# Reordering the turns of memory attention, the dt start and the group-norm rows in a decoder-layer kernel

## The diff under test

Four things are reordered; the arithmetic stays the same. In the mixer `pe_grow` stands behind 6 of 8 slices of a tile and no longer behind 5. At the start, the bias of dt (ScalarE), the rates exp(a_log) and their diagonal (ScalarE, VectorE) are computed within the first norm, the transposes of dt stand ahead of input tile 1, and VectorE's first convolution stands inside the dt chain. In memory attention the turn of prompt block 2 stands behind the first half of the next head's second query tile. In the last head, the places of the query halves are taken by four quarters (two slices each) of the first gate tile, which is left out of `pe_merge`.

```diff
--- before.py
+++ after.py
@@ -346,10 +346,14 @@
                         act_row(act, k)
                 act.wait_ge(mean_ready, at["mean"] + 1)
                 act.activation(rs[:], mean[:], ACT.Sqrt).then_inc(root_ready, 1)
+                if rows:
+                    act_dt_rates(act)
                 if more:
                     act_copied(act, 0)
                 if hi is not None:
                     for k in range(KT):
+                        if rows and k == 2:
+                            act_dt_bias(act)
                         if more and k == second:
                             act_copied(act, 1)
                         act.wait_ge(t_ready, t_count(k))
@@ -416,6 +420,8 @@
                 for k in range(KT):
                     if more and k == second:
                         dve_scaled(dve, 1)
+                    if rows and k == 3:
+                        dve_dt_rates(dve)
                     if hi is not None and k >= 3:
                         dve.wait_ge(*low[k - 3])
                     dve.scalar_tensor_tensor(two(dst[:, k if hi is None else k % 3, :]), two(src[:, k, :]), weight(k),
@@ -672,12 +678,13 @@
                 for k in range(N_GRP):
                     tile = MIXER_AT[ahead_tile(G, k)]
                     if k < 2 and G + k:
-                        pe_dense(pe, tile, xn_hi, xn_lo, part=(0, 5))
+                        at = 6 if k == 0 else 5
+                        pe_dense(pe, tile, xn_hi, xn_lo, part=(0, at))
                         if k == 0:
                             pe_grow(pe, G - 1)
                         else:
                             pe_past(pe, G)
-                        pe_dense(pe, tile, xn_hi, xn_lo, part=(5, KT))
+                        pe_dense(pe, tile, xn_hi, xn_lo, part=(at, KT))
                     else:
                         pe_dense(pe, tile, xn_hi, xn_lo)
                     if k >= 2:
@@ -756,7 +763,9 @@
             tl = cols(flat(tails), tix * n_tail, n_tail)
             sample = by_seq(rows[:, 1, SEQ - HALF:HALF])
             seqs = by_seq(cb[:, PBUF:CW])
-            act.activation(cb[:, PAD:PAD + HALF], rows[:, 0, 0:HALF], ACT.Copy)
+            ins = act.activation(cb[:, PAD:PAD + HALF], rows[:, 0, 0:HALF], ACT.Copy)
+            if n == 0:
+                ins.then_inc(norm_sems[6], 1)
             act.activation(cb[:, PAD + HALF:PBUF], rows[:, 1, 0:SEQ - HALF], ACT.Copy)
             act.activation(seqs[:, :, 0:PAD], by_seq(cols(fea, tix * (NB * PAD) + FEA["hist"][0], NB * PAD)), ACT.Copy)
             act.activation(by_seq(tl[:, PAD:n_tail]), sample[:, :, DT - PAD:DT], ACT.Copy)
@@ -1067,12 +1076,13 @@
             norm1.pe_spread(pe)
             pe_dense(pe, first, y_hi, y_lo, ready=rows_ready, part=(6, KT))
             pe_dense(pe, MIXER_AT["in", 0, 0], y_hi, y_lo)
-            pe_dense(pe, MIXER_AT["in", 0, 1], xn_hi, xn_lo, ready=norm1.ready)
             pe.wait_ge(dt_f, 1)
+            pe.wait_ge(dt_n, 1)
             for c in range(CH + 1):
                 tr = pe.transpose(psA[:, c * HEADS:(c + 1) * HEADS], dtx[:, c * P:(c + 1) * P],
                                   cst[0:HEADS, CST["ident"][0]:CST["ident"][0] + HEADS])
             pe.matmul(psA[:, W5:W5 + HEADS], cst[0:HEADS, CST["ones"][0]:CST["ones"][0] + P], a_diag, start=True, stop=True).then_inc(dt_t, 1)
+            pe_dense(pe, MIXER_AT["in", 0, 1], xn_hi, xn_lo, ready=norm1.ready)
             for u in range(2, 4):
                 pe_dense(pe, MIXER_AT["in", 0, u], xn_hi, xn_lo)
             pe.wait_ge(dt_tokd, 1)
@@ -1090,15 +1100,25 @@
             for u in range(4, N_GRP):
                 pe_dense(pe, MIXER_AT["in", 0, u], xn_hi, xn_lo)
 
+        def act_dt_rates(act):
+            act.wait_ge(fea_in, 16)
+            act.activation(acol[:], f_("alog", p=HEADS), ACT.Exp).then_inc(a_neg, 1)
+
+        def act_dt_bias(act):
+            act.wait_ge(norm_sems[5], norm1.at["t"] + 1)
+            act.activation(dtx[:, 0:T], norm1.scaled[0:HEADS, 0, :], ACT.Identity, bias=f_("dtb", p=HEADS)).then_inc(dt_f, 1)
+
+        def dve_dt_rates(dve):
+            dve.memset(cbuf[:, :, 0:PAD], 0.0)
+            dve.memset(dtx[:, T:(CH + 1) * P], 0.0)
+            dve.wait_ge(a_neg, 1)
+            chains["dve"](dve.tensor_scalar(acol[:], acol[:], -1.0, None, ALU.mult))
+            dve.tensor_scalar(a_diag, cst[0:HEADS, CST["ident"][0]:CST["ident"][0] + HEADS], acol[:], None, ALU.mult).then_inc(dt_n, 1)
+
         def act_dt(act):
             act_state_in(act, 0)
-            act.wait_ge(fea_in, 16)
-            act.wait_ge(norm_sems[5], norm1.at["t"] + 1)
-            act.activation(dtx[:, 0:T], norm1.scaled[0:HEADS, 0, :], ACT.Identity, bias=f_("dtb", p=HEADS)).then_inc(norm_sems[6], 1)
-            act.activation(acol[:], f_("alog", p=HEADS), ACT.Exp).then_inc(a_neg, 1)
-            act.wait_ge(dt_f, 1)
             act_conv(act, 0, 0)
-            act.wait_ge(dt_n, 1)
+            act.wait_ge(dt_n, 2)
             act.activation(dte, dtn, ACT.Exp).then_inc(dt_e, 1)
             act.wait_ge(dt_u, 1)
             act.activation(dtl, dtu, ACT.Ln).then_inc(dt_l, 1)
@@ -1135,17 +1155,13 @@
             link = chains["dve"]
             tt = lambda o, a, b, op: link(dve.tensor_tensor(o, a, b, op))
             ts = lambda o, a, s, op: link(dve.tensor_scalar(o, a, s, None, op))
-            dve.memset(cbuf[:, :, 0:PAD], 0.0)
-            dve.memset(dtx[:, T:(CH + 1) * P], 0.0)
-            dve.wait_ge(a_neg, 1)
-            link(dve.tensor_scalar(acol[:], acol[:], -1.0, None, ALU.mult))
-            dve.tensor_scalar(a_diag, cst[0:HEADS, CST["ident"][0]:CST["ident"][0] + HEADS], acol[:], None, ALU.mult).then_inc(dt_f, 1)
             dve.wait_ge(dt_t, 1)
             link(dve.tensor_copy(turned, psA[:, 0:W5 + HEADS]))
             dve.scalar_tensor_tensor(dtn, dtc, -1.0, dtc, ALU.mult, ALU.min).then_inc(dt_n, 1)
             link(dve.tensor_scalar(relu, dtc, 0.0, None, ALU.max))
             dve.wait_ge(dt_e, 1)
             dve.tensor_scalar(dtu, dte, 1.0, None, ALU.add).then_inc(dt_u, 1)
+            dve_conv(dve, link, 0, 0)
             dve.wait_ge(dt_u, 1)
             dve.wait_ge(dt_l, 1)
             ts(dtu, dtu, 1.0, ALU.subtract)
@@ -1163,7 +1179,6 @@
             dve.tensor_tensor(da_b, dt_tok[0:TS, 1:2, CH, :].to_broadcast([TS, NB, HEADS]),
                               c_("same_b", TS).rearrange("p (b o) -> p b o", o=1).to_broadcast([TS, NB, HEADS]),
                               ALU.mult).then_inc(dt_tokd, 1)
-            dve_conv(dve, link, 0, 0)
             dve_conv(dve, link, 0, 1)
             dve_silu(dve, 0, 0)
             dve.wait_ge(dt_dec, 1)
@@ -2153,8 +2168,12 @@
 
         def pe_h(pe):
             def ahead(h, u, part):
+
                 if h < 4:
                     pe_dense(pe, slot(n_qm, 2 * h + u), xn_hi, xn_lo, part=part)
+                else:
+                    quarter_ = 2 * (2 * u + part[0] // (KT // 2))
+                    pe_dense(pe, slot(n_merge, 0), xn_hi, xn_lo, part=(quarter_, quarter_ + 2))
 
             pe_dense(pe, slot(n_qm, 0), xn_hi, xn_lo)
             pe_mem_turns(pe)
@@ -2174,8 +2193,8 @@
                 pe_scores_h(pe, h, 3)
                 ahead(h + 1, 0, (KT // 2, KT))
                 pe_turn_h(pe, h, "sample")
+                ahead(h + 1, 1, (0, KT // 2))
                 pe_turn_h(pe, h, 2)
-                ahead(h + 1, 1, (0, KT // 2))
                 pe_values_s(pe, h)
                 pe_turn_h(pe, h, 3)
                 ahead(h + 1, 1, (KT // 2, KT))
@@ -2304,7 +2323,8 @@
 
         def pe_merge(pe):
             for m in range(KT):
-                pe_dense(pe, slot(n_merge, 2 * m), xn_hi, xn_lo)
+                if m:
+                    pe_dense(pe, slot(n_merge, 2 * m), xn_hi, xn_lo)
                 if m == 0:
                     pe.wait_ge(h_lo, KT)
                     pe.wait_ge(h_olo, 4)
```

## The program it belongs to

```python
xn = _rmsnorm(x, lw["norm1_w"])
z, xbc, dt_raw, q, k, v, qm, gates = _split_cols(xn @ lw["w_in"], IN_SPLITS)
xbc, conv_new = _causal_dwconv(xbc, conv_buf, lw["ssd_conv_w"], lw["ssd_conv_b"])
xbc = jax.nn.silu(xbc)
dt = jax.nn.softplus(dt_raw.astype(jnp.float32) + lw["dt_bias"].astype(jnp.float32))
a = -jnp.exp(lw["a_log"].astype(jnp.float32))
y, ssm_final = _ssd_chunked(xs, dt, a, bm, cm, ssm_init, math.gcd(l, SSD_CHUNK))
...
def _gated_group_rmsnorm(y, z, w, out_dtype):
    g = y * silu(z);  g = g.reshape(*shp[:-1], SSD_GROUPS, D_INNER // SSD_GROUPS)
    g = g * lax.rsqrt(jnp.mean(g * g, axis=-1, keepdims=True) + RMS_EPS)
...
def _mem_attend(qm, mem_k, mem_v):      # 4 heads of 256
    s = jnp.einsum("blhd,bmhd->bhlm", q * MEM_HEAD_DIM ** -0.5, mem_k)
    p = jax.nn.softmax(s, axis=-1)
    out = jnp.einsum("bhlm,bmhd->blhd", p, mem_v)
...
merged = (gs[:, :, 0] * (y_ssd @ w_ssd_out) + gs[:, :, 1] * (y_att @ w_attn_out)
          + gs[:, :, 2] * (y_mem @ w_mem_out))
```

## Baseline

| | before |
|---|---|
| median of 3 | 1788.84 us (1782.74 to 1790.14) |
| profiled execution | 1780.18 us, span 1778.5 us |
| matmul engine (PE) busy | 1712.6 us, 96% |
| VectorE (DVE) busy | 963.1 us, 54% |
| ScalarE (ACT) busy | 655.9 us, 37% |
| GpSimd (POOL) busy | 979.7 us, 55% |
| share of PE in the chain that ended last | 78% |
| PE busy in 1156 to 1180 us (last head of memory attention) | 21.12 of 24.00 us |
| PE busy in 49 to 84 us (dt and first features) | 30.57 of 35.00 us |
| first gate tile of the merge starts, next tile starts | 1173.91 us, 1180.37 us |

### One profiled run, no edit

The page is one execution under the profiler, slowest core; times in us unless marked ns, Lnnn a source line. Parts: engine busy times, 40 slices in busy tenths (PEclk is TensorE's granted clock), DMA queues, the critical chain, the costliest instruction groups (busy, mean ns, idle before and its releaser), DMA issues.

```text
span 1778.5 us, 35636 instructions
## 1 busy us (share of the span) xinstructions
PE 1712.6 (96%) x13777; PEld 1584.4 (89%) x13777; DVE 963.1 (54%) x1616; ACT 655.9 (37%) x1813; POOL 979.7 (55%) x1088
## 2 busy tenths in 40 slices
PE   6899999999999999998998999999999999999997
PEld 6889888899888999886777998789999999999997
DVE  6777788742875324776664632222247651662454
ACT  3556556623565201555442113320125320330231
POOL 5544455465544467122454443336677876886775
PEclk9999999999999999999999999999999999999998
DMA  3213322323133223114895375522222222223223
GB/s 143 94 48 100 109 73 85 110 72 122 50 109 110 87 83 128 37 49 128 302 309 201 96 242 191 204 104 74 84 83 71 84 84 84 83 75 92 73 83 110
DMA packets 53607, 198.50 MB, mean 112 GB/s; under 512 B 6353, under 2 KB 7378, under 8 KB 49874
## 3 DMA queue, kind: packets, MB, share of 16 engines
q1 hardware_dynamic: 41762, 134.32, 23.9%
q10 hardware_dynamic: 7056, 46.85, 7.0%
q0 software_dynamic: 4640, 15.21, 2.5%
HBM read 180.43 MB, written 15.92 MB: 110 GB/s over the span
## 4 chain that ended last, share of the span: by engine, by line
PE 78%; DVE 8%; ACT 7%; DMA 3%; issue 3%; POOL 0%; ACTq 0%; DVEq 0%; POOLq 0%; SPq 0%
PE dps L208 34%; PE dps L213 17%; PE dps L228 12%; DVE cout L930 2%; DMA ssm_p_dram<-state 1%; PE psLE L1693 1%; DMA pages<-kv_pages_dram 1%; ACT l_exp L722 1%; ACT cs_rhs L710 1%; PE psY L1417 1%; ACT cout L771 1%; PE psY L1716 1%; PE psLE L2140 1%; PE psA L1407 1%; PE psLE L2102 1%
## 5 line engine op out<-in xcount | busy, mean ns | idle before, releaser
L2636 POOL TENSOR_TENSOR w_lo<-w_raw,w_hi 128x256 fp32r<-128x256 f32 x800 | 697.4, 903 | 16.7
L2632 POOL TENSOR_SCALAR w_hi<-w_raw 128x1024 fp32r<-128x1024 f32 x200 | 223.5, 1117 | 634.8 <-PE dps L213 363.5
L208 PE MATMUL dps<-xn_hi,w_hi 128*128 128x288 f32 x1504 | 324.9, 298 | 1.0 <-ACT fin L2496 1.0
L208 PE MATMUL dps<-xn_lo,w_hi 128*128 128x288 f32 x1504 | 324.9, 298 | 0.0
L208 PEld LDWEIGHTS dps<-xn_hi,w_hi 128*128 128x128 f32 x1504 | 247.0, 190 | 2.6 <-issue 1.2
L208 PEld LDWEIGHTS dps<-xn_lo,w_hi 128*128 128x128 f32 x1504 | 243.0, 190 | 0.0
L213 PE MATMUL dps<-xn_hi,w_lo 128*128 128x288 f32 x1504 | 215.7, 296 | 0.0
L213 PEld LDWEIGHTS dps<-xn_hi,w_lo 128*128 128x128 f32 x1504 | 205.7, 189 | 0.0
L208 PE MATMUL dps<-y_hi,w_hi 128*128 128x288 f32 x824 | 176.8, 296 | 0.5 <-POOL w_hi L2632 0.5
L208 PE MATMUL dps<-y_lo,w_hi 128*128 128x288 f32 x824 | 176.6, 296 | 0.0
L228 PE MATMUL dps<-xn_hi,w_hi 128*128 128x288 f32 x624 | 143.5, 312 | 4.3 <-DVE xn_lo L363 3.9
(11 more groups left out here) (410 smaller groups left out, 2804.4 us busy)
## 6 DMA issues: line engine op xcount, KB each, us to landing
w_raw<-wstream_dram SPq DMA_DIRECT2D x209, 512.0 KB, 3.5
pages<-kv_pages_dram SPq DMA_DIRECT2D x70, 256.0 KB, 4.0
pages<-kv_pages_dram POOLq DMA_DIRECT2D x58, 256.0 KB, 4.1
st_in<-state_t_dram ACTq DMA_DIRECT2D x8, 1024.0 KB, 4.9
ssm_s_dram<-st_in ACTq DMA_DIRECT2D x8, 1024.0 KB, 6.4
kc<-mem_kt_dram ACTq DMA_DIRECT2D x4, 2048.0 KB, 9.1
vc<-mem_v_dram ACTq DMA_DIRECT2D x3, 2048.0 KB, 7.9
w_more<-wstream_dram SPq DMA_DIRECT2D x8, 512.0 KB, 4.5
```

What stands on the lines that cost most here:

```text
L208: pe.matmul(dps[:, par, b, 0:cw], w_hi[:, par, k * P:(k + 1) * P], a[:, k, c0:c0 + cw], start=(k == 0 and j == 0), stop=False)
L2632: pool.tensor_scalar(w_hi[:, par, :], w_raw[:, par, :], 1.0, 1.0, ALU.mult, ALU.mult).then_inc(w_hi_done, 1)
L2636: ins = pool.tensor_tensor(w_lo[:, par, at], w_raw[:, par, at], w_hi[:, par, at].bitcast(F32), ALU.subtract)
```

## Expected

The matmul engine (PE), busy 96% of the span, was taken as the bound, so only its idle time could be gained. Terms of about 4, 3 and 2 us made 9, perhaps 1 more from the clock: 1779 us, range 1770 to 1788.

## On the chip

Change in run time: -0.55%.

The kernel takes 1773.29 us, the median of 16 runs (1769.56 to 1781.57), against 1782.87 us before (16 runs): ratio 0.9945, 95% interval 0.9933 to 0.9957, which is 9.8 us faster, by 7.7 to 11.9 us (the two medians differ by 9.6 us). The profiled execution took 1773.15 us, span 1771.5 us. PE is busy for 1711.6 us, 1.0 us less than before, and the span is 7.0 us shorter, so 6.0 us of the difference between the two profiled executions is idle time of PE.

What follows compares the result with a forecast made beforehand.

Steps and rivals of the forecast that it cites:

- Memory attention: Heads 0 to 2 and last head: waits of 2.6 us and gaps of 1.3 and 1.0 go, 0.9 returns; net about 4 us.
- The start: Before the gated feature's 4.4 us wait: half the first convolutions (3.7 us) moved into VectorE's idle gap; gain about 3 us.
- The rates in the norm: First norm: the moved rates cost VectorE about 1 us, 0.9 of it one instruction, outweighed by the earlier transposes.
- The clock: Perhaps 1 us more gained if the shorter stall keeps the matmul clock up.
- The group-norm rows: Mixer: one more slice of a tile, 0.8 us, covers six waits of 2.4 us; gain about 2 us.
- The way to the slower side: Seven groups: rows 0.8 us later delay VectorE and next states; 6 us lost, rest eaten, about 1791 us; slower 0.06.

## Looking back

### Why the prediction was right, and where a step was not

The forecast was 1779 us with a range of 1770 to 1788, from a sum of 9 us and perhaps one more. Measured were 1773.29 us against 1782.87 us, 9.8 us less by the ratio. The total of the sum held, in part by luck: one term gave nothing, and the others came out larger than put. The level came out 5.7 us too high because it was taken from a median of three runs before, 1788.84 us, where sixteen gave 1782.87.

**Main cause.** The kernel is faster because PE idles less at two places, the start and memory attention. With the memory-attention lines alone the kernel had a ratio of 0.9975 (0.9956 to 0.9995), 4.5 us; with everything except the move of the group-norm row it had 0.9938 (0.9914 to 0.9962), as good as the whole change's 0.9945. With the changes at the start alone the ratio was 0.9986 (0.9964 to 1.0008), which does not by itself show a gain. Added to memory attention they do show one: 1771.08 us with both, 1777.41 us with memory attention alone and 1780.50 us with the start alone, measured side by side. In the traces memory attention takes 98.2 us in all four profiled kernels that have its part and 104.0 to 104.1 us in the four that don't. At the start, positions are counted from the matmul with which PE first spreads the norm's roots over the partitions. The first state product, which is PE's first product of decays and inputs, comes 5.3 to 6.5 us earlier with the changes at the start.

The gains in the two stretches, 5.8 and 5.3 to 6.5 us, add up to more than 9.8 us. In the pair of profiles before and after, the lead at the first state product was 5.2 us (93.17 and 87.96 us), and 1.0 us was left of it at the first scores of memory attention (1076.32 and 1075.35 us). The work between these two points took 983.1 us in the profile of before, but 986.2 to 990.3 us in the seven others, among them the two that keep the old start. This points to a quick execution of before rather than to a loss by the change; the change's own share was not shown.

**Memory attention: right in mechanism, somewhat low in size.** The step said that half a tile between the sample turn and the next prompt turn takes away 2.6 us of waits, that the gate tile's quarters take away about 2.3 us in the last head, and that about 0.9 us comes back as a wait for the low half of y. In the changed kernel no wait of that kind is left at the transposes, and the new wait is 0.84 us. The waits for the last head's values, 0.6 us, went too. From the first scores to the first product with y the stage fell from 104.1 to 98.2 us, 5.8 us where 4 was said; 4.7 us of it are waits that the trace names (5.5 us before, 0.8 us after), and what closed the last 1.1 us was not traced.

**The start: the gain was there, and a little larger, but the reason was only half the reason.** The step gave the gain of 3 us to one convolution, 3.7 us of work, that moves into VectorE's idle time, and counted the earlier transposes of dt (its turn) only against what the rates cost in the norm. With that convolution put back behind the dt chain, and the earlier turn kept, the first transposes of features came 52.2 us behind the norm's spread, near the three profiles with both moves (51.2 to 52.4) and not as before (55.0). With the convolution alone moved they came after 53.2 us. So the turn by itself gives 3.3 us, the convolution by itself 2.3 us, and both 3.9 us at this point (against the mean of three profiles with the old start; profiles of one order differ by up to 1.2 us): they share a slack. VectorE's first work on the turned dt began 18.3 us behind the spread (46.50 less 28.2) where it had begun 21.2 us behind it (49.33 less 28.1). The wait that the convolution fills is not its 3.7 us: VectorE waited 1.1 us for the logarithm in the kernel before, and 1.4 us with the early turn.

What else the convolution can win by the move is speed beside GpSimd, and the dt chain loses such speed. Behind the dt chain the two convolutions took 7.31 us together; with the first moved alone they took 2.59 us each, and in the whole change 3.78 and 2.58 us. The dt chain lies beside GpSimd's work now. From its first subtraction to its last product it took 4.9 us before (52.65 to 57.58) and 8.0 us after (51.87 to 59.85). The same product of 128x160 elements takes 0.32 us in one place and 0.74 to 0.75 us in another:

```profile
55.71 0.32 DVE L1136 TENSOR_TENSOR dt_tok<-feat 128x160 f32<-128x160 f32 x1
56.07 0.33 DVE L1136 TENSOR_TENSOR dt_tok<-dt_tok,feat 128x160 f32<-128x160 f32 x1
```

These are the two of the kernel before, where GpSimd stood idle until 56.11 us, just behind the start of the second. In the changed kernel they ran at 57.45 and 58.23 us, while GpSimd was splitting a weight tile (timelines of GpSimd, first before, then after):

```profile
56.11 1.21 POOL L2632 TENSOR_SCALAR w_hi<-w_raw 128x1024 fp32r<-128x1024 f32 x1 [4.63 <-PE dps L213]
57.40 5.24 POOL L2636 TENSOR_TENSOR w_lo<-w_raw,w_hi 128x256 fp32r<-128x256 f32 x4
```

```profile
55.36 1.05 POOL L2652 TENSOR_SCALAR w_hi<-w_raw 128x1024 fp32r<-128x1024 f32 x1 [1.42 <-PE dps L213]
56.50 3.07 POOL L2656 TENSOR_TENSOR w_lo<-w_raw,w_hi 128x256 fp32r<-128x256 f32 x4
```

The Trainium skill, "SBUF — State Buffer", section "Who interferes with whom", says that a VectorE instruction with two SBUF inputs contends with a GpSimd instruction that reads SBUF. The trace agrees: the product has two such inputs, and it took 0.32 us beside an idle GpSimd and 0.75 us beside the split.

**The rates in the norm: too high.** I put 1 us on VectorE's extra work there, 0.9 of it the small product with the diagonal. It had taken 0.88 us before, beside GpSimd's work, and took 0.23 us in its new place. VectorE's part of the norm ended 18.3 us behind the spread and not 18.0, so the cost was 0.3 us.

**The clock: too low at this place, not settled for the whole kernel.** Perhaps 1 us was added for it. PE's first transposes of features are followed by a whole tile and then the first state product, with no wait between. With the granted clock at 0.83 over 80 to 100 us the profile of before took 10.1 us for this; the changed kernel took 7.4 us at 1.00. The profiles with only memory attention changed and with only the group-norm row moved have 0.87 and take 9.5 and 9.3 us; those with only the start changed and with all but the row have 1.00 and take 7.4 us. Pairs of tile matmuls began 0.48 us apart at the lower of the two levels, 1.2 GHz, and 0.26 to 0.27 us apart at 2.4 GHz. So the term is 1.9 to 2.6 us here. It is not a matter of that one wait alone: with the convolution moved alone the wait was 2.6 us too, as in the changed kernel, and the clock over 80 to 100 us was 0.91. Over the whole span the two profiles of before and after have the same mean clock, 0.989. Over all executions of the side-by-side measurements the mean was 0.9864 before, 0.9862 with memory attention alone, 0.9872 with the start alone and 0.9878 with both; 0.001 of 1780 us is about 1.8 us, and single executions differ by more than that.

**The group-norm rows: this step failed.** It read six waits of 2.4 us before the row and said that one more slice of a tile, 0.8 us, would cover them for a gain of 2 us. The row's move alone gave a ratio of 1.0010 (0.9994 to 1.0026), and the whole change without it had 0.9938, against 0.9945 with it, so no gain of the row is seen. The row is the middle of a round trip: PE waits for VectorE's product over the decays before it writes the row, VectorE reads the row in its normed product, and only then may PE write the chunk's product into psY, where the row stood. In one group of the kernel before:

```profile
205.88 0.42 PE L228 MATMUL dps<-xn_hi,w_lo 128*128 128x288 f32 x2
206.75 0.62 PE L660 MATMUL psY<-cst,grs 128*128 128x128 f32 x4 [0.44 <-DVE l_exp L886]
...
209.91 0.66 PE L578 MATMUL psY<-l_exp,xdt 128*64 128x128 f32 x8
```

and in the same group of the changed kernel:

```profile
201.01 0.60 PE L666 MATMUL psY<-cst,grs 128*128 128x128 f32 x4
...
203.75 0.66 PE L584 MATMUL psY<-l_exp,xdt 128*64 128x128 f32 x8 [0.33 <-DVE feat L991]
```

VectorE's product over the decays and the last part of its normed product, first before, then after:

```profile
205.91 0.69 DVE L886 TENSOR_TENSOR l_exp<-l_exp,scores 128x512 f32<-128x512 f32 x1 [1.77 <-ACT l_exp L724]
...
209.10 0.27 DVE L982 SCALAR_TENSOR_TENSOR feat<-feat,fea,psA 128x64 f32<-128x64 f32 x1
```

```profile
199.97 0.69 DVE L895 TENSOR_TENSOR l_exp<-l_exp,scores 128x512 f32<-128x512 f32 x1 [1.77 <-ACT l_exp L731]
...
203.33 0.28 DVE L991 SCALAR_TENSOR_TENSOR feat<-feat,fea,psA 128x64 f32<-128x64 f32 x1
```

The product over the decays ended at 206.60 and at 200.66 us. From there to the chunk's product are 3.31 us and 3.09 us: the slice covers the first wait and is missing behind the row, where it had covered VectorE's reading. The way to the slower side, 6 us lost by rows that come later, was not seen either; a smaller loss is not excluded. The three profiles with the moved row wait 0.9, 1.0 and 2.1 us for the load of the states (`st_in` from DRAM), the five without it 0.2 to 0.6 us, and why was not traced.

### What to carry to other kernels

Before an instruction is moved down its engine to cover a wait, follow its result to the next instruction of the same engine that needs the reply or the same bank: the work moved ahead of it is taken from there, and only the slack of the whole round trip can be gained (here 2.4 us of waits before it became 2.3 us behind it). When work is put into a wait, look first at the wait's length and not at the work's (1.1 us against 3.7 here), and at what runs beside the work in its new place. Moves that fill the same slack don't add (2.3 and 3.3 us alone, 3.9 together), so each is to be measured without the other. A tile that is moved forward to fill gaps uncovers whatever it hid in its old place; that price can be read off the profile of before.

### What the runs showed of the hardware beyond that

The spread between executions of one kernel goes with the granted clock: of the 16 runs of the changed kernel the two slowest, 1780.18 and 1781.57 us, had a mean of 0.984, and the four that had 0.989 took 1769.56 to 1773.43 us. Half a per cent of clock, about 9 us, is as much as the whole change. At the start the places where the clock falls differ between the kernels, later less: all eight profiles show it below 1.00 somewhere in 580 to 620 us and in 800 to 820 us, and seven of them in 700 to 720 us, though the work there is shifted by up to 11 us between them.

The fall near 600 us has the same work ahead of it in all eight. In the kernel before:

```profile
598.08 0.70 PE L628 MATMUL psLE<-xds,bm 32*128 32x256 f32 x4
598.71 2.39 PE L649 MATMUL psY<-cst,feat 128*128 128x1 f32 x20
600.97 0.73 PE L208 MATMUL dps<-xn_hi,w_hi 128*128 128x288 f32 x2
601.49 0.68 PE L208 MATMUL dps<-xn_lo,w_hi 128*128 128x288 f32 x2
```

PE shows no idle time there. Twenty matmuls that write one column each, the sums of a group norm, take 2.4 us, and behind them pairs of tile matmuls begin 0.48 us apart, the lower level, for about 3 us in seven of the profiles and for 5.5 us in the one with only the start changed. A second such row of twenty, near 410 us, is followed by a fall in six of the eight. So PE can be busy without a gap and lose the clock all the same. What else decides it, and whether spreading these matmuls between others would keep the clock, was not tried.
